# Splitting the work and ordering the loads at the start of a down projection

### What is the reference?

```python
h2 = rms_norm(x, norm2_g[l])
up = h2 @ w_up[l].astype(h2.dtype)          # 1024 x 5632
up = causal_depthwise_conv(up, ffn_dw_w[l]) # width 3
gate, val = jnp.split(up, 2, axis=-1)
x = x + (jax.nn.silu(gate) * val) @ w_down[l].astype(up.dtype)   # 2816 x 1024
```

### Which lines change?

It has three parts. All low parts of u tiles are made on GpSimd (ten of the first pass were VectorE's). Around the seam, ScalarE makes the high parts of weight tiles 4 and 5 before the last convolution taps and those of u tiles 4 and 5 after them; VectorE makes the low parts of weight tiles 0 to 3 between the evacuations of the last column pair, and of 4 and 5 ahead of its last taps. SyncE issues the eight loads of `XR`, with u tiles 10 and 11 among them, ahead of weight tile 8 instead of among weight tiles 12 to 20, and u tile w+4 instead of w+1 behind weight tile w.

```diff
--- before.py
+++ after.py
@@ -1750,15 +1750,12 @@
                 for b in (0, 5, 4, 2):
                     high(n + 1, b)
             else:
-                for w in range(4):
+                for w in range(6):
                     d_high(w)
-                    u_high(w)
+                    if w < 4:
+                        u_high(w)
             tap_gate(PLAIN + n)
-        d_high(4)
-        u_high(4)
         tap_value(NFF - 1)
-        d_high(5)
-        u_high(5)
         silu(NFF - 1)
 
         def into(t, n):
@@ -1785,7 +1782,7 @@
         for w in range(88):
             if w >= 6:
                 d_high(w)
-            if 6 <= w < 22:
+            if 4 <= w < 22:
                 u_high(w)
             if 30 <= w < 52:
                 u_high(w - 8)
@@ -1874,11 +1871,6 @@
             h, l = self.EWT[w % DW]
             q.wait_ge(S.dwh1, w + 1)
             q.tt(l, self.EWR[w % DW], f32(h), ALU.subtract).then_inc(S.dwl1)
-
-        def u_low(u):
-            h, l = self.EU[u % 22]
-            q.wait_ge(S.duh1, u + 1)
-            q.tt(l, self.EUR[u % 22], f32(h), ALU.subtract).then_inc(S.dul1)
 
         g, v = [b[:, 2:2 + NTOK] for b in self.ub]
         p1, u2, p5 = self.p1[:, :], self.u2[:, :], self.p5[:, :]
@@ -1961,33 +1953,28 @@
                 gated(i)
             if more:
                 s_sums(n + 1)
+            else:
+                d_low(0)
             shared_end(n)
             if more:
                 s_lows(n + 1, 0, 1)
+            else:
+                d_low(1)
+                d_low(2)
             gate_end(n)
             if more:
                 s_lows(n + 1, 2)
             else:
-                d_low(0)
-                u_low(0)
+                d_low(3)
             value(n)
             if more:
                 s_lows(n + 1, 3)
-            else:
-                d_low(1)
         value_end(NQ - 1)
-        u_low(1)
+        for w in range(4, 6):
+            d_low(w)
         taps(0, NFF - 1)
-        d_low(2)
-        u_low(2)
-        d_low(3)
-        u_low(3)
         taps(1, NFF - 1)
-        d_low(4)
-        u_low(4)
         gated(NFF - 1)
-        d_low(5)
-        u_low(5)
 
         def evacuate(p, j):
             n, c = 4 * (p % 2) + j, HALF[p // 2]
@@ -2004,8 +1991,6 @@
         for w in range(88):
             if w >= 6:
                 d_low(w)
-            if 6 <= w < 10:
-                u_low(w)
             for p in range(3):
                 if 0 <= w - 22 * (p + 1) - 7 < 4:
                     evacuate(p, w - 22 * (p + 1) - 7)
@@ -2052,8 +2037,7 @@
 
         for n in range(NQ):
             added(n)
-        q.wait_ge(S.dul1, 10)
-        for u in range(10, 22):
+        for u in range(22):
             u_low(u)
         for n in range(1, 4):
             summed(0, n)
@@ -2149,15 +2133,16 @@
         d_load(7)
         spill(NFF - 1)
         u_load(8)
-        d_load(8)
         u_load(9)
-        for w in range(9, 88):
+        for n in range(NT):
+            q.wait_ge(S.prd1, 7 * NQ)
+            q.dma(self.XR[:, n, :], self.io["s_x1"][n, :, :]).then_inc(S.dxr, 16)
+            if n in (1, 3):
+                u_load(10 + n // 2)
+        for w in range(8, 88):
             d_load(w)
-            if w < 21:
-                u_load(w + 1)
-            if 12 <= w < 20:
-                q.wait_ge(S.prd1, 7 * NQ)
-                q.dma(self.XR[:, w - 12, :], self.io["s_x1"][w - 12, :, :]).then_inc(S.dxr, 16)
+            if 8 <= w < 18:
+                u_load(w + 4)
             if 29 <= w < 51:
                 u_load(w - 7)
         for n in range(2):
```

### What does the profiler show before the change?

The page is one execution under the profiler, slowest core; times in us unless marked ns, Lnnn a source line. Parts: engine busy times, 40 slices in busy tenths (PEclk is TensorE's granted clock), DMA queues, the critical chain, the costliest instruction groups (busy, mean ns, idle before and its releaser), DMA issues.

```text
span 2815.8 us, 32004 instructions
## 1 busy us (share of the span) xinstructions
PE 2757.2 (98%) x12631; PEld 2234.7 (79%) x12631; DVE 1686.9 (60%) x2153; ACT 1108.0 (39%) x1548; POOL 519.9 (18%) x449
## 2 busy tenths in 40 slices
PE   9999999999999999999999999999999999999998
PEld 7877668788888788888878888666787888888887
DVE  6776554689999743333334444665638776775353
ACT  4312542343333443321236565655255222224332
POOL 1223111000110142110002223123421000004431
PEclk9999999999999999999999999999999999999999
DMA  3215532434444564335523322764642222225553
GB/s 122 83 68 153 143 76 105 139 104 124 124 127 120 182 214 128 125 139 176 195 76 103 105 73 76 202 195 151 219 162 106 79 90 78 83 79 191 168 166 104
DMA packets 131972, 362.58 MB, mean 129 GB/s; under 512 B 17384, under 2 KB 22120, under 8 KB 131824
## 3 DMA queue, kind: packets, MB, share of 16 engines
q1 hardware_dynamic: 111856, 304.21, 33.7%
q0 software_dynamic: 19968, 56.34, 6.9%
HBM read 280.62 MB, written 79.86 MB: 128 GB/s over the span
## 4 chain that ended last, share of the span: by engine, by line
PE 82%; DVE 9%; ACT 4%; issue 2%; DMA 2%; POOL 1%; SPq 0%; DVEq 0%; POOLq 0%; ACTq 0%
PE ps L215 80%; DVE cacc L186 1%; ACT PB L180 1%; PE ps L218 1%; POOL ga L183 1%; DVE PB L186 1%; DVE cv L186 1%; DVE tl L183 0%; DVE YA L183 0%; DMA raw<-in_w_win 0%; DVE AL L186 0%; DVE stk L183 0%; DVE sqacc L183 0%; ACT gt L180 0%; DVE wl L183 0%
## 5 line engine op out<-in xcount | busy, mean ns | idle before, releaser
L215 PE MATMUL ps<-AH,wh 128*128 128x512 f32 (+1 forms) x1104 | 446.8, 405 | 18.4 <-DVE T L183 5.7
L215 PE MATMUL ps<-AH,wl 128*128 128x512 f32 (+1 forms) x1104 | 431.8, 391 | 0.0
L215 PE MATMUL ps<-AL,wh 128*128 128x512 f32 (+1 forms) x1104 | 431.6, 391 | 0.0
L215 PEld LDWEIGHTS ps<-AH,wh 128*128 128x128 f32 (+1 forms) x1104 | 206.7, 187 | 73.2 <-issue 11.8
L215 PE MATMUL ps<-stk,stk 128*128 128x512 f32 (+3 forms) x832 | 242.1, 405 | 11.8 <-DVE small L195 6.0
L215 PEld LDWEIGHTS ps<-AH,wl 128*128 128x128 f32 (+1 forms) x1104 | 206.5, 187 | 46.9
L215 PEld LDWEIGHTS ps<-AL,wh 128*128 128x128 f32 (+1 forms) x1104 | 207.0, 188 | 44.2 <-issue 2.9
L215 PEld LDWEIGHTS ps<-stk,stk 128*128 128x128 f32 x832 | 146.4, 190 | 80.5 <-issue 32.6
L183 DVE TENSOR_TENSOR wl<-raw,wh 128x1024 fp32r<-128x1024 f32 (+1 forms) x76 | 112.8, 1485 | 149.9 <-ACT wh L180 134.8
L215 PE MATMUL ps<-euh,ewt 128*128 128x512 f32 x640 | 199.1, 391 | 1.8 <-DVE eul L183 1.8
L180 ACT ACTIVATE wh<-raw 128x1024 fp32r<-128x1024 f32 (+3 forms) x123 | 120.8, 983 | 112.7 <-PE ps L215 105.2
(11 more groups left out here) (316 smaller groups left out, 6127.2 us busy)
## 6 DMA issues: line engine op xcount, KB each, us to landing
ewr<-in_dn SPq DMA_DIRECT2D x88, 256.0 KB, 3.1
dwr<-in_dn SPq DMA_DIRECT2D x88, 256.0 KB, 3.0
pwr<-in_w_up SPq DMA_DIRECT2D x38, 512.0 KB, 4.1
swr<-in_w_gu SPq DMA_DIRECT2D x38, 512.0 KB, 3.7
raw<-in_w_w2in SPq DMA_DIRECT2D x32, 512.0 KB, 4.4
scr_u<-cv SPq DMA_DIRECT2D x22, 512.0 KB, 2.6
eur<-scr_u SPq DMA_DIRECT2D x44, 256.0 KB, 3.1
scr_u<-uu SPq DMA_DIRECT2D x22, 512.0 KB, 5.0
```

Source lines behind the costliest of these rows:

```text
L215: return Issued(self, self.e.matmul(out, l, r, start=start, stop=stop))
```

### How fast was the old version?

| | |
|---|---|
| time, median of 3 | 2817.06 us (2814.93 to 2817.6) |
| the profiled execution | 2817.6 us, span 2815.8 us |
| TensorE busy | 2757.2 us, 98% |
| VectorE busy | 1686.9 us, 60% |
| ScalarE busy | 1108.0 us, 39% |
| GpSimd busy | 519.9 us, 18% |

### What was expected?

The prediction took TensorE to bound the kernel, also in the first block's down projection, with SyncE's new load order setting the end. Its losses, 8.7 + 17.8 = 26.5 us, gave about 2843 us, range 2833 to 2852.

### What happened to the run time?

Slower: a run takes 1.2% more time than it did.

The changed kernel takes 2850.56 us (2846.18 to 2852.07) against 2816.96 us of the kernel before on the same chip: ratio 1.0118, 95% interval 1.01 to 1.0136, so 33.6 us slower. The profiled execution took 2849.58 us, its span is 2847.8 us.

The account below looks back on a forecast made before the run.

Parts of the forecast that it names:

- the seam: Start of the first block's down projection: VectorE waits for a weight tile, TensorE for the last PSUM bank; no net gain.
- The serial loop: Steps behind weight tile 8: each u load waits on ScalarE's conversion; 4.45 us against 2.67 for ten steps, 17.8 us lost.
- The XR queue: Before step 8: eight XR loads, 4.2 MB, ahead of weight tile 8 take 10.6 us; step 8 starts 8.7 us later.
- the later spill: Before step 8, in the conversion time of weight tile 8: 0.5 us allowed for the spill coming later.
- The strongest rival outcome: Down projection: nine weight tiles' lookahead hides XR loads and loop, 4.3 us go, 2813 us; faster 0.03, within 0.2% 0.04.

### Why the kernel is slower, and where the prediction was off

**The forecast** was 2843 us, 26.5 us more than before, in a range of 2833 to 2852; the kernel took 2850.56 us. In the profiled executions the down projection grew by 32.4 us.

**The main cause** is the new order in SyncE's queue: 29.2 of the 32.4 us that the down projection grew. With the old order of loads alone put back the kernel took 2821.15 us instead of 2850.56. It acts through two things, each shown by undoing it alone.

**The serial loop** (forecast 17.8 us; right in mechanism and size). The u load four tiles ahead may start only when the u tile just converted is done, and the next weight tile's load stands behind it in the same queue. So a weight tile is fetched only after the one before it has landed and been converted: 4.58 us a step against 12 matmuls in 2.72, for ten steps, with one weight tile in flight at a time and nine buffers for them. The ten steps took 45.84 us of TensorE instead of 27.2, 18.6 us lost. The forecast had 4.45 and 2.67 us a step. Its 2.67 counts 90 matmuls in 20 us, of which the edges of that window cut some: their starts are 0.227 us apart. Its 2.9 us of landing is not in the rows it pointed to, where weight tile 8 was converted 2.62 us after its issue; in the loop a weight tile landed after 3.02 us in the mean. Issuing the same u loads one step ahead of the weight tiles instead of four took the time to 2835.45 us and removed all ten waits, although the XR loads stayed in front. The Trainium skill (DMA: Bandwidth & Descriptors, section "Anatomy of one DMA — SWDGE (gpsimd) path") says that DMA engines do not wait on semaphores, any such wait is held on the issuing sequencer before dispatch. The trace agrees: SyncE stood 44.9 us, in ten waits, on ScalarE's u conversions, while the weight loads behind it were free to go.

**The XR queue** (forecast 8.7 us with 0.5 us for the later spill in it; step 8 came 12.1 us late, of which 8.3 are the XR loads'). TensorE started step 8 at 986.60 us; before, it started at 974.02 us, counted out from its matmuls, and the whole projection started 0.5 us earlier. Weight tile 8, behind eight loads of 512 KB, landed 10.5 us after its issue. From the last gated tile, for whose spill it waits, to its conversion it took 18.2 us instead of 6.9: 11.4 us more, where the forecast had 10.6 for the queue. Moving the XR loads behind weight tiles 20 to 27 took the kernel to 2839.51 us, and step 8 came 8.3 us earlier, counted from the first matmul; the rest of the lateness stayed without any XR load in front, and there TensorE's one wait ahead of step 8 was that of 6.38 us for its last bank: the rest is the seam's.

**The step that failed is the seam**, where the last columns hand over to the down projection. The prediction said "no net gain at the start" and gave the later spill 0.5 us. The seam cost time of its own, 3.2 us of length with the old loads (ratio 1.0016, interval 1.0006 to 1.0026), and it delayed the loads: the last gated tile was ready at 965.72 us instead of 961.90. Of this delay of 3.8 us, 0.5 are the later start of the whole projection and 0.5 were forecast; the 2.8 left are most of the 3.4 us between 8.7 and 12.1. Two things made it. VectorE's subtraction of weight tile 0 now stands in front of the last evacuations and waited 4.50 us for the tile; that was seen, but not priced. And four of VectorE's operations between 947 and 954 us took 1.22, 1.52, 1.58 and 1.75 us, where the same ones take 0.69, 0.69, 1.23 and 0.69 alone, while GpSimd now subtracts at the same time: 2.8 us that the prediction did not have. Of these, 2.2 us fell behind VectorE's last wait for a weight tile, and so ahead of the last evacuation with no slack between. TensorE stood 5.79 us for its last bank. No run separated these two shares.

**What the sum left out** is the clock behind the start. The matmuls after the 5.79 and 7.69 us waits, and those from 1034.0 to 1036.9 us in steps 18 and 19, came 0.43 us apart (granted clock 0.50, the 1.2 GHz level) instead of 0.23 (1.00, 2.4 GHz). Step 18 began 30.7 us late, counted from the first matmul, and the end of the down projection came 32.4 us late; the last 1.7 us are that. The terms 12.1 + 18.6 + 1.7 make the 32.4 us. Against the forecast's 26.5 they are 3.4, 0.8 and 1.7 us more.

**The strongest rival outcome**, that reading nine weight tiles ahead would hide both the XR loads and the loop, for 2813 us, fell because buffers help only if the queue may issue into them: in the changed kernel SyncE held weight tile 9 back until 985.50 us, and its buffer had been free since the end of step 0.

**GpSimd is not the cause**, though the profile names it as releaser (what ended the wait) of 22.3 us of TensorE's waits. With the low parts of u tiles 8 to 21 on VectorE, at 0.68 instead of 1.29 us, TensorE waited 22.1 us and the kernel took 2852.75 us. A releaser is the last link; the cost is in the loop it hangs on.

### What carries over to other kernels?

Before a load is moved ahead in a queue that issues in order, write down what it waits for and what stands behind it: a wait that depends on the consumer of the load just in front turns a deep prefetch into a serial loop, at landing plus conversion per step. Large loads that nobody needs soon belong behind the loads that the next steps need, not in front. When the profile blames one engine for many equal small waits, compare their period with that engine's own time: 4.58 us a step was not GpSimd's 1.29.

### What did the runs show of the hardware?

VectorE and GpSimd slowed each other when both subtracted within SBUF. GpSimd's two subtractions from 949.51 us took 3.93 us together, against 1.29 each alone, while VectorE's subtraction rose from 0.69 to 1.75 us; yet VectorE's `ub<-ps,p`, with one input in PSUM, kept its 0.68 us in the midst of it. With the old order of loads put back, VectorE's subtraction of weight tile 1 fell where GpSimd was idle but for 0.06 us, and took 0.69 us instead of 1.22. The Trainium skill (SBUF — State Buffer, "Who interferes with whom") says that a VectorE instruction with two SBUF inputs contends with a GpSimd instruction that reads SBUF, and one with at most one, outside the 2-port performance modes, does not. The trace agrees in both, 1.75 and 0.68 us.

TensorE's clock stayed at its upper level through steps 9 to 17 (granted 1.00 from 990 to 1032 us), with a wait of 0.33 to 1.94 us in each step of 4.3 to 4.9 us, and fell within step 18, after one more wait of 1.83 us (granted 0.50 from 1034.0 to 1036.9 us). With the XR loads moved behind weight tiles 20 to 27, ten steps with waits of 1.07 to 1.73 us followed each other at full clock (granted 1.00 from 980 to 1045 us).
